# Casting the first block's FFN weights straight into the tile buffers, and loading the input projection in column ranges

## What was changed

The host now also hands over the FFN weights in tile order, in float32 (`w_gu`, `w_dn`). GpSimd casts each tile by one DMA straight into its WGU or WD buffer for block 0, the first two and the first three of them right after W_IN and the first half of W_OUT are issued. SyncE stores each buffer from there into the scratch tensors, from which blocks 1 to 7 load as before. A further cast into a buffer waits until TensorE has used the tile that it held and until that tile's store is done. The casts of block 0's mixer phase are gone; the later ones are issued in the turns of block 0's FFN. W_IN comes in six column ranges with a semaphore each, the meta pass takes its products in the order of these ranges, and the load of the second half of w_out waits for the fifth of them.

```diff
+W_IN_PARTS = {"lr": (2304, 2320), "kvg": (1024, 1792), "kvs": (512, 768), "qs": (0, 512), "qg": (768, 1024),
+              "r": (1792, 2304)}
...
-    w_fg = di("w_ffn_gate", [D, DFF])
-    w_fu = di("w_ffn_up", [D, DFF])
-    w_fd = di("w_ffn_down", [DFF, D])
+    w_gu = di("w_gu", [NFC, 128, 2, 8, 128])
+    w_dn = di("w_dn", [2, 11, 128, 2, 512])
...
+        def wd_used(n):
+
+            q, r = divmod(n, 11)
+            return (p_wd, 10 * q + r + 1) if r < 10 else (p_dn, 4 * q + 4)
+
+        def wgu_there(n):
+
+            if n < NFC:
+                return wgu_cast[n % 2], 16 * (n // 2 + 1)
+            return wgu_ld[n % 2], 16 * ((n - NFC) // 2 + 1)
+
+        def wd_there(n):
+            if n < N_DN:
+                return wd_cast[n % 3], 16 * (n // 3 + 1)
+            return wd_ld[n % 3], 16 * (n // 3 + 1 - stored(n % 3))
+
+        def stored(i):
+
+            return (N_DN - i + 2) // 3
...
-                pe.wait_ge(w_in_ld, 16)
+                pe.wait_ge(w_in_ld["lr"], 16)
                 pe.wait_ge(mt_ht, 1)
                 mm_group(PB[1][0:16, 0:16], [(W_IN[:, kk, 2304:2320], HMT[:, kk, :]) for kk in range(8)]).then_inc(p_glr, 1)
                 free[1] = ((glr, 1),)
-                mm_group(PB[2][:, 0:16], [(W_IN[:, kk, 512:640], HMT[:, kk, :]) for kk in range(8)]).then_inc(mt_k, 1)
-                free[2] = ((mt_kmt, 2),)
+                pe.wait_ge(w_in_ld["kvg"], 16)
...
-            def casts():
-                n = 0
+            def first_ffn():
+
                 for fc in range(NFC):
-                    for m, w in enumerate((w_fg, w_fu)):
-                        if n >= 8:
-                            cast_wait(pool, n - 8)
-                        pool.dma_start(out=wgu_s[fc, :, m, :, :],
-                                       in_=w[:, fc * 128:(fc + 1) * 128].rearrange("(k p) n -> p k n", p=128)).then_inc(cast_done[n % 8], 16)
-                        n += 1
-                    yield
-                for hf in range(2):
-                    for s in range(11):
-                        cast_wait(pool, n - 8)
-                        pool.dma_start(out=wd_s[hf, s], in_=w_fd[s * 256:(s + 1) * 256, hf * 512:(hf + 1) * 512]
-                                       .rearrange("(f p) n -> p f n", p=128)).then_inc(cast_done[n % 8], 16)
-                        n += 1
-                        yield
+                    if fc >= 2:
+                        pool.wait_ge(p_u, fc - 1)
+                        pool.wait_ge(wgu_st[fc % 2], 16 * (fc // 2))
+                        cast_gu(fc)
+                    yield
+                for n in range(N_DN):
+                    if n >= 3:
+                        pool.wait_ge(*wd_used(n - 3))
+                        pool.wait_ge(wd_st[n % 3], 16 * (n // 3))
+                        cast_dn(n)
+                    yield
+
+            def cast_gu(fc):
+                pool.dma_start(out=WGU[fc % 2][:], in_=w_gu[fc]).then_inc(wgu_cast[fc % 2], 16)
+
+            def cast_dn(n):
+                pool.dma_start(out=WD[n % 3][:], in_=w_dn[n // 11, n % 11]).then_inc(wd_cast[n % 3], 16)
 
             def setup():
-                pool.dma_start(out=W_IN[:], in_=w_in.rearrange("(k p) n -> p k n", p=128)).then_inc(w_in_ld, 16)
+                for part, (c0, c1) in W_IN_PARTS.items():
+                    pool.dma_start(out=W_IN[:, :, c0:c1], in_=w_in[:, c0:c1].rearrange("(k p) n -> p k n", p=128)).then_inc(w_in_ld[part], 16)
                 pool.dma_start(out=W_OUT[:, 0:4, :], in_=w_out[0:512, :].rearrange("(k p) n -> p k n", p=128)).then_inc(w_out_ld, 16)
+                for fc in range(2):
+                    cast_gu(fc)
+                for n in range(3):
+                    cast_dn(n)
...
-            def with_casts(g, c):
-                for _ in g:
-                    step(c)
-                    yield
-                for _ in c:
-                    pass
-
             setup()
-            period(turns(True, False, False), none(), none(), none(), with_casts(mixer(0), casts()), none())
+            period(turns(True, False, False), none(), none(), none(), mixer(0), none())
             pool.wait_ge(c_late, 16 * N_CLATE)
             for b in range(nblk):
                 nx = b + 1 < nblk
-                period(turns(nx, b > 0, True), none(), last_ln(b - 1) if b > 0 else none(), none(),
+                period(turns(nx, b > 0, True), first_ffn() if b == 0 else none(), last_ln(b - 1) if b > 0 else none(), none(),
                        mixer(b + 1) if nx else none(), none())
...
+                sp.wait_ge(w_in_ld["qg"], 16)
                 sp.dma_start(out=WO32[:, :, :], in_=w_out[512:1024, :].rearrange("(k p) n -> p k n", p=128)).then_inc(wo32_ld, 16)
...
+            def first_ffn():
+
+                for fc in range(NFC):
+                    sp.wait_ge(*wgu_there(fc))
+                    sp.dma_start(out=wgu_s[fc], in_=WGU[fc % 2][:]).then_inc(wgu_st[fc % 2], 16)
+                    yield
+                for n in range(N_DN):
+                    sp.wait_ge(*wd_there(n))
+                    sp.dma_start(out=wd_s[n // 11, n % 11], in_=WD[n % 3][:]).then_inc(wd_st[n % 3], 16)
+                    yield
+
             def ffn(b):
                 for fc in range(NFC):
                     n = b * NFC + fc
-                    if b == 0:
-                        cast_wait(sp, 2 * fc)
-                        cast_wait(sp, 2 * fc + 1)
-                    if n >= 2:
-                        sp.wait_ge(p_u, n - 1)
+                    sp.wait_ge(p_u, n - 1)
+                    if b == 1 and fc < 2:
+                        sp.wait_ge(wgu_st[fc], 16 * 11)
                     sp.dma_start(out=WGU[n % 2][:], in_=wgu_s[fc]).then_inc(wgu_ld[n % 2], 16)
                     yield
-                for hf in range(2):
-                    for s in range(11):
-                        n = (b * 2 + hf) * 11 + s
-                        if b == 0:
-                            cast_wait(sp, 2 * NFC + 11 * hf + s)
-                        if n >= 3:
-                            q, r = divmod(n - 3, 11)
-                            if r < 10:
-                                sp.wait_ge(p_wd, 10 * q + r + 1)
-                            else:
-                                sp.wait_ge(p_dn, 4 * q + 4)
-                        sp.dma_start(out=WD[n % 3][:], in_=wd_s[hf, s]).then_inc(wd_ld[n % 3], 16)
-                        yield
+                for m in range(N_DN):
+                    n = b * N_DN + m
+                    sp.wait_ge(*wd_used(n - 3))
+                    if b == 1 and m < 3:
+                        sp.wait_ge(wd_st[n % 3], 16 * stored(n % 3))
+                        sp.wait_ge(wd_st[(n + 1) % 3], 16 * stored((n + 1) % 3))
+                    sp.dma_start(out=WD[n % 3][:], in_=wd_s[m // 11, m % 11]).then_inc(wd_ld[n % 3], 16)
...
+def ffn_layout(gate, up, down):
+
+    cols = lambda w: w.reshape(8, 128, NFC, 128).transpose(2, 1, 0, 3)
+    gu = np.ascontiguousarray(np.stack([cols(gate), cols(up)], axis=2))
+    dn = np.ascontiguousarray(down.reshape(11, 2, 128, 2, 512).transpose(3, 0, 2, 1, 4))
+    return gu, dn
```

More of the change, by code:

```diff
@@ L221, in build @@
         sem = lambda n: es.enter_context(nc.semaphore(n))
-        (w_in_ld, w_out_ld, wo32_ld, c_head, c_mix, c_late, meta_ld, wg2_ld, sink_ld) = (
-            sem(n) for n in ("w_in_ld", "w_out_ld", "wo32_ld", "c_head", "c_mix", "c_late", "meta_ld", "wg2_ld", "sink_ld"))
+        (w_out_ld, wo32_ld, c_head, c_mix, c_late, meta_ld, wg2_ld, sink_ld) = (
+            sem(n) for n in ("w_out_ld", "wo32_ld", "c_head", "c_mix", "c_late", "meta_ld", "wg2_ld", "sink_ld"))
+        w_in_ld = {n: sem(f"w_in_ld_{n}") for n in W_IN_PARTS}
         x_ld = [sem(f"x_ld{i}") for i in range(4)]
@@ L227, in build @@
         wd_ld = [sem(f"wd_ld{i}") for i in range(3)]
-        cast_done = [sem(f"cast_done{i}") for i in range(8)]
+        wgu_cast = [sem(f"wgu_cast{i}") for i in range(2)]
+        wd_cast = [sem(f"wd_cast{i}") for i in range(3)]
+        wgu_st = [sem(f"wgu_st{i}") for i in range(2)]
+        wd_st = [sem(f"wd_st{i}") for i in range(3)]
         out_st = [sem(f"out_st{i}") for i in range(4)]
@@ L261, in build @@
         N_CLATE = 4
-        def cast_wait(e, n):
-            e.wait_ge(cast_done[n % 8], 16 * (n // 8 + 1))
         def tensor(pe):
@@ L331, in meta_head @@
                 free[1] = ((glr, 1),)
-                mm_group(PB[2][:, 0:16], [(W_IN[:, kk, 512:640], HMT[:, kk, :]) for kk in range(8)]).then_inc(mt_k, 1)
-                free[2] = ((mt_kmt, 2),)
+                pe.wait_ge(w_in_ld["kvg"], 16)
                 mm_group(PB[4][0:16, 0:512], [(HMT[:, kk, :], W_IN[:, kk, 1280:1792]) for kk in range(8)]).then_inc(p_vg, 1)
-                mm_group(PB[5][0:16, 0:128], [(HMT[:, kk, :], W_IN[:, kk, 640:768]) for kk in range(8)]).then_inc(mt_v, 1)
                 for m in range(2):
@@ L338, in meta_head @@
```

(21 more changed lines are left out.)

## The computation

```python
def layer(x, meta, p):
    h = layer_norm(concat([meta, x], axis=1), p.ln_in_g, p.ln_in_b)      # 16 meta tokens in front
    proj = h @ w_in + b_in                                               # 1024 -> 2320
    q_s, k_s, v_s, q_g, k_g, v_g, r_g, g_lr = split(proj)                # 512,128,128,256,256,512,512,16
    o_s = sliding_window_gqa(q_s, k_s, v_s, sinks)                       # 8 heads, window 128, meta tokens visible
    log_g = log_sigmoid(g_lr @ w_gate_lr2 + b_gate_lr2) / 16
    o_g = rms_norm(chunked_gla(q_g, k_g, v_g, log_g), gla_norm_g) * silu(r_g)
    h = layer_norm(ALPHA * h + concat([o_s, o_g]) @ w_out, p.ln1_g, p.ln1_b)
    a = silu(h @ w_gate) * (h @ w_up)                                    # 1024 -> 2816
    h = layer_norm(ALPHA * h + a @ w_down, p.ln2_g, p.ln2_b)
    return h[:, 16:]
```

## Baseline

| what | value |
|---|---|
| median of 3 runs | 2299.12 us |
| lowest run | 2297.66 us |
| profiled execution, its own time | 2293.14 us |
| span of the slowest core in it | 2291.0 us |
| spans of the 8 cores | 2278.6 to 2291.0 us |
| TensorE matmul busy | 1672.9 us (73%) |
| VectorE busy | 1061.7 us (46%) |
| GpSimd busy | 395.6 us (17%) |
| mean granted TensorE clock, by core | 0.866 to 0.880 of full speed |

### One profiled run, no edit

The page is one execution under the profiler, slowest core; times in us unless marked ns, Lnnn a source line. Parts: engine busy times, 40 slices in busy tenths (PEclk is TensorE's granted clock), DMA queues, the critical chain, the costliest instruction groups (busy, mean ns, idle before and its releaser), DMA issues.

```text
span 2291.0 us, 26799 instructions; the slowest of 8 cores (2278.6 to 2291.0 us)
## 1 busy us (share of the span) xinstructions
PE 1672.9 (73%) x8472; PEld 789.1 (34%) x8472; DVE 1061.7 (46%) x1783; ACT 443.1 (19%) x759; POOL 395.6 (17%) x359
## 2 busy tenths in 40 slices
PE   1513578778797878869687777978788696878895
PEld 0201333333343423334233333433333343433342
DVE  2412544545545364543645354453645436454533
ACT  0201213310132102320033101321123201331110
POOL 0434200211112110220103111121102201121101
PEclk9666799879998889979898898988999798988997
DMA  9999131114311241103411142112511044111543
GB/s 204 138 101 108 20 129 46 60 31 164 105 44 36 83 165 60 43 27 122 150 48 60 38 161 95 44 42 76 176 57 47 24 132 148 46 51 51 166 137 112
DMA packets 115977, 203.06 MB, mean 89 GB/s; under 512 B 53595, under 2 KB 59627, under 8 KB 115841
## 3 DMA queue, kind: packets, MB, share of 16 engines
q1 hardware_dynamic: 57924, 161.47, 22.0%
q0 software_dynamic: 57920, 39.89, 11.8%
HBM read 207.65 MB, written 34.08 MB: 106 GB/s over the span
## 4 chain that ended last, share of the span: by engine, by line
PE 57%; DVE 14%; DMA 11%; issue 10%; POOL 5%; SPq 1%; DVEq 1%; ACT 1%; POOLq 0%; ACTq 0%
PE PB L279 38%; PE PB L572 13%; DMA wgu_s<-w_ffn_gate 4%; PE PB L288 3%; DMA WGU<-wgu_s 3%; DVE H L825 3%; DMA wd_s<-w_ffn_down 2%; POOL LSP L1124 2%; POOL PT L1166 2%; DMA BTOK<-b_in 1%; DVE SGF L1078 1%; DMA out<-H 1%; DVE VG L1010 1%; DVE HT L907 1%; POOL PT L1169 1%
## 5 line engine op out<-in xcount | busy, mean ns | idle before, releaser
L279 PE MATMUL PB<-HT,WGU 128*128 128x512 bf16 x2816 | 724.9, 419 | 90.4 <-DMA WGU<-wgu_s 82.9
L279 PEld LDWEIGHTS PB<-HT,WGU 128*128 128x128 bf16 x2816 | 295.9, 107 | 493.3 <-issue 239.8
L572 PE MATMUL PB<-WD,AT 128*128 128x512 bf16 x1408 | 313.7, 379 | 1.4 <-DMA WD<-wd_s 1.1
L1078 DVE SCALAR_TENSOR_TENSOR SGF<-SGF,PB 128x512 f32<-128x512 f32 x176 | 120.6, 685 | 348.4 <-ACT SGF L790 348.4
L790 ACT ACTIVATE SGF<-PB 128x512 f32<-128x512 f32 x176 | 105.1, 597 | 770.1 <-PE PB L279 715.6
L572 PEld LDWEIGHTS PB<-WD,AT 128*128 128x128 bf16 x1408 | 135.3, 98 | 168.1 <-issue 17.5
L449 PE MATMUL PB<-VS,PT 128*128 128x65 bf16 x256 | 37.0, 214 | 207.6 <-POOL PT L1169 142.0
L288 PE MATMUL PB<-IDENT,H 128*128 128x128 f32 x512 | 82.4, 315 | 124.8 <-DVE H L825 120.6
L1166 POOL TENSOR_TENSOR PT<-PT,MCUR 128x512 bf16<-128x512 bf16 x64 | 83.9, 1311 | 442.3 <-ACT PT L722 442.3
L279 PE MATMUL PB<-HT,W_IN 128*128 128x512 bf16 (+1 forms) x640 | 147.5, 383 | 12.9 <-DVE HT L907 12.9
L1083 DVE SCALAR_TENSOR_TENSOR AT<-SGF,PB 128x512 bf16<-128x512 f32 x176 | 120.9, 687 | 65.6 <-PE PB L279 55.0
(11 more groups left out here) (135 smaller groups left out, 1810.4 us busy)
## 6 DMA issues: line engine op xcount, KB each, us to landing
WGU<-wgu_s SPq DMA_DIRECT2D x176, 512.0 KB, 3.2
WD<-wd_s SPq DMA_DIRECT2D x176, 256.0 KB, 2.6
H<-x SPq DMA_DIRECT2D x32, 512.0 KB, 4.0
out<-H POOLq DMA_DIRECT2D x32, 512.0 KB, 3.3
wgu_s<-w_ffn_gate POOLq DMA_DIRECT2D x22, 256.0 KB, 20.7
wgu_s<-w_ffn_up POOLq DMA_DIRECT2D x22, 256.0 KB, 20.9
wd_s<-w_ffn_down POOLq DMA_DIRECT2D x22, 256.0 KB, 18.5
W_IN<-w_in POOLq DMA_DIRECT2D x1, 4640.0 KB, 42.5
```

The costliest lines, as they stand in the source:

```text
L279: i = pe.matmul(out_ap, lhsT=l, rhs=r, start=(idx == 0), stop=(idx == n - 1))
L572: i = pe.matmul(PB[4 + j][:, :], lhsT=AT[:, fc, j * 128:(j + 1) * 128], rhs=WD[n % 3][:, sub, :], start=(fc == 0), stop=(fc == NFC - 1))
L1078: dve.scalar_tensor_tensor(out=SGF[:], in0=SGF[:], scalar=1.0, in1=PB[pg][:, :], op0=ALU.add, op1=ALU.mult).then_inc(sgx, 1)
```

## Timing with the edit

Run time went up by 1.9%.

The changed kernel took 2346.79 us (median; lowest 2338.61) against 2300.76 us for the kernel before: a ratio of 1.0193, 95% interval [1.0154, 1.0231]. It is slower by 46 us, where 55 us less were forecast. The profiled execution took 2348.21 us, its slowest core 2345.8 us.

What follows compares the result with a forecast made beforehand. Before block 0's FFN, it took TensorE to be held by GpSimd's masks, late behind waits for cast DMAs. Gains of 68 and 7 us less costs of 15 and 5 gave 55 us off 2299, or 2244 us; range 2220 to 2278 us.

Steps and rivals of the forecast that it cites:

- The step on the masks: Before block 0's FFN: TensorE's two long waits for GpSimd's masks fall to a few microseconds, FFN about 68 us earlier.
- The head's 7 us: Head: the W_IN wait of 22.1 us mostly goes, BTOK still ends the meta pass at 55.6 us; gain 7 us.
- The step that failed: Block 0's gate/up tiles: a 1 MB read takes 5 us against 3.2, showing only in the first tiles; cost 5 us.
- The down tiles: Block 0's down tiles: three buffers give 2.3 to 2.6 us a tile against 1.8 of TensorE work; cost about 15 us.
- The rival named: Block 0's FFN: casts into buffers take 20.6 us, 170 us lost against 75 gained, about 2395 us; over 2% slower 0.08.
- The forecast's sign: Whole kernel: 55 us faster; faster by over 2% 0.62, within 2% 0.30, slower by over 2% 0.08.

## Looking back

### Why the prediction was wrong

The main cause: the casts of gate/up tiles stand in GpSimd's queue behind the mixer steps of the turn before, so a cast is issued only when TensorE is about to need it, and most of its 7.0 us lie open. TensorE waited 89.9 us for these casts in block 0, and block 0's gate/up stretch grew from 214.6 to 306.1 us. Two runs show it from both sides. The changed kernel with each cast issued one turn earlier, nothing else changed, had 16.1 us of such waits and took 2283.2 us against 2341.7 us, a ratio of 0.9873 [0.9787, 0.9959] to the kernel before: with that one move the change is a gain. The kernel before, with its plain loads moved from SyncE's queue to that place in GpSimd's, had 59.2 us of waits for them in that stretch instead of 3.9, a stretch of 278.5 us instead of 214.6, and a ratio of 1.028 to itself.

Point by point:

- The prediction said that block 0's FFN would start about 75 us earlier, 68 of them because GpSimd's mask operations no longer stand behind waits for casts, 7 from the head. It started 78.7 us earlier (286.1 to 207.4). Taken from the fourth and last transpose of block 0's first layer norm (89.1 us before, 81.3 after), 7.8 us of this are the head and 70.9 the rest of the mixer (197.0 to 126.1 us). The step on the masks was right: the two long waits of 65.5 us are gone, the longest of the others is 5.3 us instead of 11.0, and all waits for masks between that transpose and the FFN fell from 86.8 to 16.8 us.
- The head's 7 us came as 7.8, but not by the path that the prediction gave, so that number was partly luck. It let the head end on the bias table BTOK as before. In the changed kernel what ends it is the load of w_out's second half, which the change holds back behind W_IN: ScalarE scales these weights, and TensorE stood 14 us behind it. With W_IN in one load and no load held back, the fourth transpose came at 94.75 us, so the ranges with the held-back load are worth 13 us; that kernel's head is 5.6 us longer than the one before the change, likeliest for the five FFN tiles cast in it, which is only argued.
- The step that failed: the price of a gate/up cast "shows only in the first tiles, where no mixer work lies between them: 5 us". It cost 91.5 us. The step set the landing time against the time between tiles, as if each cast left when its buffer came free. It didn't ask what stands ahead of it in its own queue. In the kernel before, SyncE issued these loads and its queue held nothing but transfers, so it could run ahead of TensorE by a tile, and TensorE waited 3.9 us for them in the whole stretch; GpSimd's queue is the one whose mixer steps TensorE waits for. With 13 waits in the 20 turns that needed a further cast, the second buffer was of no use in most of them. Some 24 us of the 91.5 remain with the cast a turn ahead (238.6 against 214.6). About 12 of them are waits, where the longer transfer and the two buffers count, which the step had priced at 5; the other 12 are slower matmuls (176.7 us busy against 165.0).
- TensorE also ran at a lower clock. In the first part of the gate/up stretch, where the layer norms run, the granted clock was 0.79 of full speed against 0.90, in the rest 0.79 against 0.86. The windows (stretch and its length; busy times of TensorE's matmuls and weight loads, VectorE, ScalarE, GpSimd; clock; DMA share; GB/s) of the kernel before and then of the changed one:

```profile
286.10:362.00 75.90, 57.33 (x240) 26.50 (x240) 34.40 (x52) 9.72 (x17) 5.82 (x4) 0.90 0.34 111
362.00:500.70 138.70, 107.65 (x606) 50.96 (x606) 68.22 (x124) 42.41 (x72) 27.63 (x23) 0.86 0.11 37
```

```profile
207.40:340.00 132.60, 64.03 (x243) 26.65 (x248) 36.05 (x54) 9.71 (x17) 12.87 (x17) 0.79 0.46 112
340.00:513.50 173.50, 110.88 (x586) 51.76 (x597) 67.04 (x122) 42.37 (x72) 31.64 (x30) 0.79 0.21 53
```

- Those figures are means over the two levels, 1.2 and 2.4 GHz (in the changed kernel the clock was 0.50 from 247.5 to 255 us and 1.00 from 257.5 to 270). The matmuls of the gate/up stretch were busy for 174.9 us instead of 165.0, and 17 of 846 are missing in the trace of the changed kernel; at the mean of the others that makes 10 to 14 of the 91.5 us slower matmuls, and the rest is idle time. The prediction had no term for the clock. What set it there was not tested: with the cast a turn ahead it was 0.72 in the first part, where TensorE was busy for 0.70 of the time against 0.48 in the changed kernel, and 0.88 in the rest. The DMA engines were 0.21 to 0.46 busy in the two parts of the changed kernel's stretch, so on the mean their capacity was not what was missing; within one cast (404.7 to 410.1 us) they moved nothing until 406 us and were 0.81 busy from then to 410.
- The down tiles were priced at 15 us and cost 25.0 (41.9 to 66.9). The mechanism was right, the size was off: a down cast of 512 KB read landed in 4.9 us, where 3.3 was taken from output stores of the same size, and a store in 3.2 where 2.6 was taken. Without those stores the stretch was 57.1 us, so the stores with the waits on them are some 10 us of it, which leaves 15 for the casts.
- The rival named, casts of 20.6 us each, did not occur: they landed in 7.0 and 4.9 us. The forecast's sign was lost to a wait that neither the sum nor the rival held.

The Trainium skill, "DMA: Bandwidth & Descriptors", section "Rules for kernel authors", says to issue a DMA early and to wait on its semaphore late; the runs agree, by 58.5 us for one turn. The same page of the Trainium skill, section "SWDGE vs HWDGE vs iDMA", has a cast during DMA issued by GpSimd only. By it the casts could not have gone to SyncE's queue, and the turn within GpSimd's is what is left to choose; no run here shows that.

### What to carry to other kernels

When a transfer moves to another engine's queue, read what stands ahead of it there, not only how long it takes: an issue behind work that the consumer also waits for has no lead, however many buffers there are. Put the issue of the next tile ahead of a turn's own work in a shared queue; here that one move gave back 58.5 us. And before a gain from freed waits is summed, ask whether the moved transfers now sit among the same engine's later steps, as they did among its earlier ones.

### What the runs showed of the hardware

- A cast DMA from DRAM into the tile buffer, 1 MB read and 512 KB written, landed in 7.0 us (5.3 to 6.4 in the five other traces with such casts); a plain load of 512 KB in 3.3 us. A cast of 512 KB to 256 KB took 4.9 us (4.5 to 5.4), while GpSimd's plain 512 KB stores landed in 3.1 us. Within one 1 MB cast of the changed kernel (404.7 to 410.1 us) the DMA engines moved nothing in the first 1.3 us and were 0.81 busy in the 4 us behind them. In the mixer phase of the kernel before, with eight in flight, each 256 KB cast took some 20 us. The latency of a single cast couldn't be read from those.
- A plain load of 512 KB issued by GpSimd took 4.0 us, by SyncE 3.5 us, in the same run. Over 20 loads that is 10 us at most, beside the 64 us by which the stretch grew when the loads moved to GpSimd's queue.
